# Summing the squares of the second half of a fused norm on TensorE instead of VectorE

### What does this kernel compute?

```python
def rms_norm(x, gain):
    xf = x.astype(jnp.float32)
    y = xf * lax.rsqrt(jnp.mean(xf * xf, axis=-1, keepdims=True) + RMS_EPS)
    return (y * gain.astype(jnp.float32)).astype(x.dtype)

# first block (second block alike, without the modulation gt, sc, sh)
x = x + gt_m * rms_norm(y @ w_out, g_post_mix)            # join 1
h = rms_norm(x, g_pre_ffn) * (1.0 + sc_f) + sh_f
y = (gelu(gate) * val) @ w_down                           # from h @ w_up
x = x + gt_f * rms_norm(y, g_post_ffn)                    # join 2
u = rms_norm(x, norm_mix_pre)                             # second block: joins 4 and 5
```

### Which lines change?

In half 1 of joins 1, 2 and 4, the squares are no longer added on VectorE. TensorE reduces each of the eight squared tiles by its own four one-column matmuls and accumulates them in PSUM. In half 0, VectorE still adds, and the plan of steps is altered in both halves: the square of a tile is placed in the same step as its addition, the sum of tile j-1 behind the addition of tile j, and the planned distance of two tiles goes from 3.2 to 2.2 us in half 0 and from 2.0 to 1.8 in half 1, with one step fewer. The last join (`final`) keeps its steps.

```diff
@@ residual(s, half, final)
         p.put("r_bc", s, half)
         yield 1.2
-        if final:
-            for j in range(8):
-                p.put("r_add", s, half, j)
+        sums = []
+        for j in range(8):
+            p.put("r_add", s, half, j)
+            if final:
                 p.put("r_store", s, half, j)
                 yield 1.4
+                continue
+            b, free = p.use_sq(s, ("np", "rows2", s, half, j) if half else ("raS", s, j))
+            p.put("r_sq", s, half, j, b, free)
+            if half:
+                sums.append((j, b))
+            else:
+                p.sums.append((s, half, j, b))
+            if j:
+                p.add_sums(lambda entry: entry[2] < j)
+            yield 1.8 if half else 2.2
+            if len(sums) > 1:
+                p.put("r_sum", s, half, *sums.pop(0))
+        if final:
             return
-        for j in range(9):
-            if j < 8:
-                p.put("r_add", s, half, j)
-            if j:
-                b, free = p.use_sq(s, ("raS", s, half, j - 1))
-                p.put("r_sq", s, half, j - 1, b, free)
-                p.sums.append((s, half, j - 1, b))
-            p.add_sums(lambda entry: entry[2] < j - 1)
-            yield 2.0 if j == 8 else 2.0 if half else 3.2
         yield 1.0
         p.add_sums()
-        if not half:
+        if half:
+            p.put("r_sum", s, half, *sums.pop(0))
+        else:
             yield 1.0
         p.put("r_rows2", s, half)
         p.put("r_fac2", s, half)
@@ TensorE
+            def r_sum(s, half, j, b):
+                if half:
+                    w.wait_ge(*done("rA", "sq", s, half, j))
+                    rows_of(PSS[:, half, :], sqb[s][b], j == 0, j == 7).then_inc(*mark("np", "rows2", s, half, j))
+
             def r_rows2(s, half):
-                w.wait_ge(*done("raS", s, half, 7))
-                rows_of(PSS[:, half, :], ss[s][:, HALF[half]], True, True).then_inc(*mark("np", "rows2", s, half))
+                if half == 0:
+                    w.wait_ge(*done("raS", s, 7))
+                    rows_of(PSS[:, half, :], ss[s][:, HALF[half]], True, True).then_inc(*mark("np", "rows2", s, half, 7))
@@ VectorE
             def r_sum(s, half, j, b):
+                if half:
+                    return
                 c = HALF[half]
@@ ScalarE, r_fac2
-                w.wait_ge(*done("np", "rows2", s, half))
+                w.wait_ge(*done("np", "rows2", s, half, 7))
```

More of the change, by code:

```diff
@@ L1653, in tensor @@
                      "att_t": att_t, "att_out": att_out, "fft_w": fft_w, "fft_c": fft_c, "fft_s": fft_s, "fft_mid": fft_mid,
-                     "r_rows": r_rows, "r_bc": r_bc, "r_rows2": r_rows2, "r_bc2": r_bc2, "lru_ri": lru_ri, "pool": pool, "hg_v": hg_v,
+                     "r_rows": r_rows, "r_bc": r_bc, "r_sum": r_sum, "r_rows2": r_rows2, "r_bc2": r_bc2, "lru_ri": lru_ri, "pool": pool, "hg_v": hg_v,
                      "hg_sc": hg_sc, "hg_t": hg_t, "hg_o": hg_o, "hg_st": hg_st, "hg_out": hg_out, "merge": merge}
@@ L2039, in r_sum @@
                 else:
-                    w.wait_ge(*done("raS", s, half, j - 1))
+                    w.wait_ge(*done("raS", s, j - 1))
                     m = tt(ss[s][:, c], ss[s][:, c], sqb[s][b], ALU.add)
-                m.then_inc(*mark("raS", s, half, j))
+                m.then_inc(*mark("raS", s, j))
             def r_fac2(s, half):
```

### What does the profiler show before the change?

How to read it: one execution, slowest core, us unless ns; L and a number is a source line. 1 busy time by engine, 2 the same in 40 slices (tenths; PEclk the granted TensorE clock), 3 DMA queues, 4 the chain that set the end, 5 groups by cost and what they waited for, 6 DMA issues and landing times.

```text
span 2959.2 us, 31204 instructions
## 1 busy us (share of the span) xinstructions
PE 2788.2 (94%) x12966; PEld 2158.1 (73%) x12966; DVE 1286.0 (43%) x1604; ACT 875.6 (30%) x1312; POOL 882.3 (30%) x413
## 2 busy tenths in 40 slices
PE   6788889989999999979999999999999999999996
PEld 3656646768888888757777777777677888888885
DVE  5645622766444353565757522222555111111115
ACT  4412553432212121234545321111344111222112
POOL 1321113434333333334212111111245433333224
PEclk8999999999999999989999999999999999999998
DMA  6453246311111111223112221111322111111113
GB/s 229 172 137 97 70 152 232 108 66 54 47 50 50 43 50 50 95 91 114 50 58 91 80 72 50 48 63 54 121 93 105 59 50 43 50 50 50 43 50 135
DMA packets 86429, 245.98 MB, mean 83 GB/s; under 512 B 10768, under 2 KB 25616, under 8 KB 86288
## 3 DMA queue, kind: packets, MB, share of 16 engines
q1 hardware_dynamic: 78256, 219.25, 21.8%
q10 hardware_dynamic: 4608, 14.92, 1.3%
q0 software_dynamic: 3424, 9.81, 0.9%
HBM read 206.87 MB, written 37.07 MB: 82 GB/s over the span
## 4 chain that ended last, share of the span: by engine, by line
PE 83%; DVE 8%; ACT 3%; DMA 2%; issue 2%; POOL 2%; SPq 1%; ACTq 0%; POOLq 0%; DVEq 0%
PE ps L1298 24%; PE ps L1300 23%; PE ps L1299 23%; PE pc L1648 3%; PE pss L1598 1%; PE ps L1515 1%; PE ps L1336 1%; DMA adaw<-in_w_ada 1%; PE ps L1461 1%; POOL whl L2825 1%; DVE y L1666 1%; DVE pad L1672 1%; DVE pad L1666 1%; POOL hid L2825 1%; DVE act L1672 1%
## 5 line engine op out<-in xcount | busy, mean ns | idle before, releaser
L2825 POOL TENSOR_TENSOR whl<-wraw,whl 128x1024 fp32r<-128x1024 f32 (+1 forms) x247 | 638.5, 2587 | 1622.7 <-ACT whl L2383 1622.5
L1298 PE MATMUL ps<-act,whl 128*128 128x512 f32 x2464 | 998.0, 405 | 53.4 <-DVE act L1666 15.9
L1300 PE MATMUL ps<-act,whl 128*128 128x512 f32 x2464 | 972.7, 395 | 0.0
L1299 PE MATMUL ps<-act,whl 128*128 128x512 f32 x2464 | 972.6, 395 | 0.0
L1298 PEld LDWEIGHTS ps<-act,whl 128*128 128x128 f32 x2464 | 468.5, 190 | 197.1 <-issue 77.7
L1299 PEld LDWEIGHTS ps<-act,whl 128*128 128x128 f32 x2464 | 469.1, 190 | 105.1 <-issue 7.9
L1300 PEld LDWEIGHTS ps<-act,whl 128*128 128x128 f32 x2464 | 468.0, 190 | 103.4
L2383 ACT ACTIVATE whl<-wraw 128x1024 fp32r<-128x1024 f32 (+1 forms) x247 | 256.3, 1038 | 428.1 <-PE ps L1300 391.2
L1298 PE MATMUL ps<-hid,whl 128*128 128x512 f32 x864 | 340.6, 394 | 5.4 <-POOL hid L2825 5.4
L1300 PE MATMUL ps<-hid,whl 128*128 128x512 f32 x864 | 338.3, 392 | 0.0
L1299 PE MATMUL ps<-hid,whl 128*128 128x512 f32 x864 | 338.0, 391 | 0.0
(11 more groups left out here) (315 smaller groups left out, 2430.0 us busy)
## 6 DMA issues: line engine op xcount, KB each, us to landing
wraw<-in_w_in SPq DMA_DIRECT2D x63, 512.0 KB, 3.3
wraw<-in_f1u SPq DMA_DIRECT2D x47, 512.0 KB, 3.2
wraw<-in_f2d SPq DMA_DIRECT2D x36, 512.0 KB, 3.2
wraw<-in_f2u SPq DMA_DIRECT2D x35, 512.0 KB, 3.3
wraw<-in_w_out SPq DMA_DIRECT2D x32, 512.0 KB, 3.2
x<-in_w_ada SPq DMA_DIRECT2D x32, 512.0 KB, 6.4
xs<-y SPq DMA_DIRECT2D x24, 512.0 KB, 6.5
x<-in_xT ACTq DMA_DIRECT2D x16, 512.0 KB, 8.7
```

What stands on the lines that cost most here:

```text
L1298: pe.matmul(PSB[g.bank][:, :], hi, src[:, 0, k, c], start=e == 0, stop=False)
L1299: pe.matmul(PSB[g.bank][:, :], hi, src[:, 1, k, c], start=False, stop=False)
L1300: m = pe.matmul(PSB[g.bank][:, :], lo, src[:, 0, k, c], start=False, stop=e == len(ks) - 1)
L2825: return g_.tensor_tensor(out, a, b, op)
```

### How fast was the old version?

| what | value |
|---|---|
| median of 3 executions | 2961.07 us (2957.35 to 2961.54) |
| the profiled execution, own time | 2961.07 us |
| its span | 2959.2 us |
| granted TensorE clock, mean | 0.969 |
| PE busy | 2788.2 us (94%) |
| PEld busy | 2158.1 us (73%) |
| DVE busy | 1286.0 us (43%) |
| ACT busy | 875.6 us (30%) |
| POOL busy | 882.3 us (30%) |
| PE's share of the chain that ended last | 83% |
| DVE's share of that chain | 8% |
| DVE additions into `ss` (x70), mean of one | 1056 ns |

### Did it help?

New time over old: 1.0096, so slower.

The kernel after takes 2990.42 us (median of 4, 2983.91 to 2992.25) against 2961.31 us before: slower, by a ratio of 1.0096 with a 95% interval of 1.0077 to 1.0115. That is some 28 us. Its profiled execution has a span of 2983.0 us against 2959.2, and the same mean clock, 0.969. TensorE's busy time is 2808.1 us, 20 more than before; VectorE's is 1261.2, 25 less.

What follows compares the result with a forecast made beforehand. TensorE, 94% busy, was taken to bound the kernel. Half 1's cost of 9.6 us less half 0's gain of 12.5 gave about -3 us: 2958 us, in a range of 2947 to 2970.

Steps and rivals of the forecast that it cites:

- Half 1: Joins 1, 2 and 4: seven more sets of row matmuls cost 16.6 us, hidden input waits return about 7, net 9.6 us lost.
- Half 0, the waits for the next input: Joins 1 and 4: rows matmul moves up 8 to 10 us, so the 4.5 us waits go; new wait of 2 each.
- three terms, 5, 3 and 3: Half 0's gains in us: 5 from waits at joins 1 and 4, 3 at join 2, 3 of clock; given as 11 to 13.
- The 2 us: Half 0, joins 1 and 4: new wait charged at each, as VectorE hardly keeps the closer pace.
- The clock in half 0: Some 3 us of clock regained in half 0, since 1325 to 1340 us ran at 0.52.
- Join 2: Half 0 at join 2: VectorE lags by 17.1 us with its total work unchanged; 3 us less expected.
- The strongest way to the other side: TensorE stands at each early-placed sum, nothing is hidden, 16.6 us come on top: near 2973 us; slower by over 0.2%: 0.22.

### Why was the prediction wrong?

The prediction was a draw, 2958 us in a range of 2947 to 2970; the kernel took 2990.42, outside it. The main cause of the loss, about 18 of 28 us, is that the new steps of half 0 (closer together, and one fewer) bring TensorE to the reduction of half 0's squares 7.3 us before VectorE has their sum, at joins 1 and 4 (a join adds a projection to the residual stream and norms the result, one half of the positions after the other). With the steps of half 0 alone changed, the kernel took 2979.59 us against 2960.07 (ratio 1.0062). With all as changed but this reduction, and what follows it, held back by 8 us of planned matmuls, it took 2969.63 against 2961.99 (ratio 1.0025, where the change has 1.0096). The other 11 us are TensorE's own work on half 1's sums: with that half alone changed, it took 2973.58 against 2960.07 (ratio 1.0038).

- **Half 1: the mechanism was right, the price a little low.** The prediction charged seven more sets of row matmuls (the one-column matmuls of a sum) at each of three joins, 16.6 us, less 7 us of waits for the next projection's input that the shorter chain hides, so 9.6 us. Measured alone, the loss was some 11 us. Those waits did fall, from 7.1 us to 0.8 over the three joins. But a set takes 0.88 us in the stream of matmuls, not 0.79, so the sets cost 18.5 us. That was found by leaving out three quarters of six of the eight sums, which took 2960.25 us and put the kernel level with before (0.9982 to 1.0001): the 7.5 added sets that stayed cost about what the waits gave back.

- **Half 0, the waits for the next input: right that they go, wrong in what comes for them.** This is the step that failed. Half 0 was to give back 11 to 13 us (its three terms, 5, 3 and 3, add up to 11; 12.5 went into the sum), and it cost 18. The prediction expected the waits of 4.5 us for the next projection's input (`act`) at joins 1 and 4 to vanish and charged 2 us of new wait at each. At join 1 the wait for `act` did fall, from 7.5 us to 0.4. But the new waits are 7.3 and 5.9 us at join 1, and 7.3 and 3.7 at join 4: the first for half 0's sum, the second for the sum that opens half 1. The 2 us were a guess at how far VectorE falls behind. The trace of before could have sized it. ScalarE, then VectorE, at join 1:

```profile
543.66 0.61 ACT L2383 ACTIVATE sq<-y 128x512 f32<-128x512 f32 x1
544.95 0.60 ACT L2383 ACTIVATE y<-ps 128x512 f32<-128x512 f32 x1 [0.67 <-PE ps L1300]
545.58 0.63 ACT L2383 ACTIVATE sq<-y 128x512 f32<-128x512 f32 x1
```

```profile
546.25 1.36 DVE L1666 TENSOR_TENSOR ss<-ss,sq 128x512 f32<-128x512 f32 x2 [2.06 <-ACT sq L2383]
```

VectorE's last two additions ended at 547.61 us, and TensorE came to half 0's sum at 547.66, so nothing was to spare. The first of the two is for a tile of half 1, whose square (545.58) VectorE had stood 2.06 us for; half 0's own last square was there at 544.27. So the sum could have come some 2.7 us sooner at most (an estimate from these rows: 2.06 us of standing and about 0.7 for that addition), where the reduction was to move up by 8 to 10. Measured from half 0's first broadcast matmul, which opens its steps, the sum was there at 34.7 us before and at 34.4 after, while TensorE's arrival moved from 34.7 to 27.1.

- **Why VectorE can't follow** shows in the chain of waits of the kernel after, at join 1 (start, us):

```profile
523.59 0.67 DVE y L1685
524.30 0.04 issue
524.35 0.06 DVE y L1679
524.41 2.34 issue
526.75 0.68 DVE ss L1679
527.43 0.67 DVE y L1685
528.19 0.70 DVE y L1679
528.94 0.52 issue
529.46 0.59 ACT y L2398
530.07 0.64 ACT sq L2398
530.73 0.69 DVE ss L1679
531.42 0.67 DVE y L1685
```

One round, from 523.59 to 531.42, does two tiles of half 0 and takes 7.8 us, 3.9 for a tile, where the plan allows 2.2 us. VectorE scales and adds (`y`); ScalarE, whose order puts the square of that sum first, stands behind the addition before it copies half 1's next tile out of PSUM (`ACT y`) and squares it (`ACT sq`); and VectorE waits for that square. An addition that takes 0.70 us at 528.19 takes 2.4 of the round at 524.35 (the 0.06 and the 2.34 before 526.75), as GpSimd works beside it.

- **The second wait was not foreseen at all.** The prediction took `apply` of half 0, which writes the next projection's input, to run for nothing beside half 1's last tiles. In the kernel after, VectorE has `apply` ahead of the last two additions for half 1, whose first reduction waits for them. In its chain of waits:

```profile
552.59 0.87 PE pss L1556 x2
553.49 0.76 DVE tm L1685
...
567.07 1.81 DVE ss L1679
568.92 1.86 PE pc L1274 x8
```

From half 0's second broadcast at 552.59 on, some 14 us of VectorE and ScalarE lie between it and the last addition at 567.07, and TensorE has stood 5.9 us when it starts at 568.92. With the reduction held back by 8 us, this wait is gone too.

- **The clock in half 0: the sign was wrong.** 3 us were to come back. At join 1 the stretch from half 0's broadcast to half 1's ran at a granted clock of 0.87 and not 0.97, and the same matmuls took 3.8 us more; at join 4, 0.89 and not 0.94, 3.2 us more. Only join 2 gained, 0.83 and not 0.78.

- **Join 2: right.** The prediction said 3 us less; its half 0 takes 58.6 us and not 63.1. That is 4.5 us. TensorE's wait for the sum there fell from 17.1 to 7.0, while the next one, for the reciprocals, grew from 1.3 to 3.7.

- **The strongest way to the other side**, as the prediction named it, was that TensorE stands at the early sums of half 1, near 2973 us. The time went further that way, and by another road: with half 1 alone changed no wait for a square shows (TensorE is busy for all of its 31.4 us), and it was half 0's sum that it stood at.

Whether the closer steps or the new order of squares and sums matters more could not be told apart cleanly, since either alone brings most of the loss: with the old distance of steps put back (3.2 us) the kernel took 2985.96 us, with the old order put back 2982.89. At join 1, the new order at the old distance makes VectorE's sum later (36.2 us behind half 0's broadcast, where the kernel before had it at 34.7). The closer steps in the old order bring the sum 2.4 us sooner (32.3), but TensorE 5.5 us sooner (29.2).

### What carries over to other kernels?

In a kernel whose engines each follow a fixed order, find the time at which the producer is really done before moving its consumer up: if the producer has been finishing just as the consumer arrives, most of the move becomes a wait, and the work queued behind it is late too. Read that arrival and that finish from one fixed event in both traces, here the broadcast. And work that leaves an engine with slack for one that is 94% busy is paid for in full there: 21 sets of 0.88 us are 18.5 us over three joins, while of VectorE's 25 us of relief some 6 came back, as shorter waits of TensorE.

### What did the runs show of the hardware?

In these traces, a VectorE addition of two SBUF tensors that starts while GpSimd works ends only after GpSimd has ended. From the timeline of the kernel after, VectorE:

```profile
524.35 2.48 DVE L1679 TENSOR_TENSOR y<-y,x 128x512 f32<-128x512 f32 x1
...
528.19 0.69 DVE L1679 TENSOR_TENSOR y<-y,x 128x512 f32<-128x512 f32 x1
```

and GpSimd:

```profile
523.89 2.39 POOL L2840 TENSOR_TENSOR whl<-wraw,whl 128x1024 fp32r<-128x1024 f32 x1 [5.18 <-ACT whl L2398]
```

GpSimd ends at 526.28 and the addition at 526.83, 0.55 us later; the same addition at 528.19, with GpSimd idle, takes 0.69. In that trace all 15 additions `y<-y,x` and all 21 `ss<-ss,sq` that start inside a GpSimd instruction end 0.55 to 0.64 us after it, while the 45 additions `y<-y,ps`, which have one input in PSUM, keep their 0.67 to 0.69 us. The Trainium skill says in "SBUF — State Buffer", under "SBUF: two separate sides", that VectorE and GpSimd share one pair of ports, that whichever of a VectorE operation with two SBUF inputs and a GpSimd operation that reads SBUF starts first holds it for the whole instruction, and that the other blocks. The trace agrees: 2.48 us against 0.69.

A one-column matmul of a 128x128 block in float32 is two records, and four of them took 0.88 us in the stream of TensorE at full clock, though they reduce only 512 columns of squares. The 512-column matmuls of the projection start 0.23 us apart at that clock (1342.67, 1342.90 and 1343.12 us in the kernel before), so one such set costs as much TensorE time as 3.8 of them (0.88 / 0.23).
